# The first norm's squares summed over the blocks on TensorE, in an eight-core hybrid encoder kernel

## Chip, cores, metric

The kernel runs on all 8 cores of one Trainium2 chip. Each core gets its own copy of the inputs (a window of the 512 tokens and the weights) and writes 64 rows of the output, with no exchange between cores. The metric is the device time in microseconds (us) of the slowest of the eight cores.

## The reference, cut to what matters

Two layers on a (1, 512, 1024) float32 input. Only the start of layer 0 matters here: an RMS norm, and one wide projection of the normed rows.

```python
def rms_norm(x, g):
    xf = x.astype(jnp.float32)
    y = xf * lax.rsqrt(jnp.mean(xf * xf, axis=-1, keepdims=True) + EPS)
    return (y * g.astype(jnp.float32)).astype(x.dtype)
...
    qa, ka, va, ra, ga, qb, kb, vb = split_cols(h @ w_in, AB_SPLITS)
```

For each of the 512 tokens the norm needs the sum of 1024 squares. The kernel holds x transposed: 1024 features as 8 blocks of 128 partitions, 512 tokens along the free axis. So the sum over features is a sum over 8 blocks and then over 128 partitions.

## The kernel before, in words

Every matrix product is made of float32r parts: a tile is split into a high part (ScalarE, a copy) and a low part (VectorE, the difference), and three products (high by high, low by high, high by low: lines 1310 to 1312, helper `three`) are accumulated. A unit of weights is 128 x 1024; 25 units (u0 to u24) make the first projection. The norm's factor is not applied to x ahead of the products: the projection works on x times the gain, and the factor (`rinv`, per token along the free axis, or `rinv_col`, per token along the partitions) is applied when a result is taken out of PSUM.

The order of the first mixer is written out by hand in one table, `SEQ0`, which ScalarE, VectorE and TensorE each walk, acting only on the steps that are theirs. The steps that matter here:

- `hfN`, `hiN` (ScalarE) and `lfN`, `loN` (VectorE): high and low part of weight unit N (`lfN` and `hfN` its first half); `hhN` and `hlN`: high and low part of block N of x.
- `uN:a-b` (TensorE): the groups a to b of unit N, all three products of each. u0 and u1 run over the 8 blocks of x as these arrive; a group waits for `hl` of its block.
- `sqN` (ScalarE, `square_block`): the squares of block N, 128 x 512, into `ssq` (N = 0) or one of two buffers `sqs`.
- `addN` (VectorE, `add_square`, line 974): `ssq += sqs[N % 2]`, N = 1 to 7.
- `ssq` (TensorE, `sum_squares`): four products with one column (line 1372) give the sums with tokens on the partitions, one product with `ones` (128 x 128) as the stationary tile (line 1373) gives them along the free axis on all partitions. All in plain float32.
- `root` (ScalarE, `roots`): square roots of both, `root_col` (line 680) and `root` (line 687, in the buffer of `sqs[0]`). `rinv` (VectorE, `inverses`): their reciprocals (lines 981, 988).
- `ae0`, `ae1` (VectorE): results of u0 and u1 out of PSUM, times `rinv`; `be4` (ScalarE): results of u2 to u4, times `rinv_col`. `z0` (TensorE): the first attention scores, from `ae0` and `ae1`.

Further on, TensorE runs 4 more projections, two convolutional feed-forward parts and the second mixer; norms 1 and 2 use `square_block`, `add_square` and `sum_squares` in the same way (line 1373 again for norm 1). Loads of weights go through SyncE's queue into a ring of buffers, each waiting for VectorE to have used its buffer. Before anything else, 12 products of `ones` with `ones` (line 1378) run on TensorE.

Of the kernel before, what the change touches and what calls it, by code (L numbers as in the profile page):

```python
# [96 lines left out]
SEQ0 = """  # L97
hf0 hh0 hl0 lf0 u0:0-1 hh1 sq0 hl1 hf1 lf1 u1:0-1 u0:1-2 u1:1-2 sq1 add1 hh2 hh3 hl2 hl3 u0:2-3 u1:2-3 u1:3-4 u0:3-4
hi0 lo0 sq2 add2 hh4 hl4 hh5 hl5 hi1 lo1 u0:4-5 u1:4-5 u0:5-6 sq3 add3 sq4 hh6 hh7 hl6 hl7 u0:6-7 u1:5-6 u0:7-8
u1:6-7 u1:7-8 add4 hi2 lo2 add5 u2:0-8 sq5 sq6 add6 hi3 sq7 hi4 lo3 add7 ssq root rinv u3:0-8 lo4 u4:0-8 be4.0 hi5  # L100
lo5 lo6 ae0 hi6 hi7 ae1 lo7 z0 be4.1 be4.2 be4 hi8 gt u5:0-2 sig0 gtc lo8 gz gabs z1 u5:2-3 left0 turn0 u5:3-6 u5:6-8
cp0 glog u6:0-4 sig1 ae5 gs u6:4-8 gexp ae6 left1 z2 gd sig2 gkd lo9 hi9 turn1 z3 gdec hi10 lo10 left2 u7:0-3 sig3
u7:3-8 left3 u8:0-8 hi11 hi12 u9:0-8 cp1 turn2 hi13 lo11 u10:0-8 be10.0 be10.1 u11:0-5 be10.2 be10 hi14 pv0 lo12 lo13
lo14 u11:5-8 cp2 turn3 ae11 hi15 u12:0-3 cp3 lo15 oh0 ol0 pv1 u12:3-8 oh1 u13:0-8 hi16 u14:0-8 hi17 u15:0-8 hi18 lo16
ol1 lo17 be15.0 be15.1 be15.2 be15 u16:0-4 hi19 gkv0 lo18 u16:4-8 gst0 lo19 u17:0-2 hi20 ae16 u17:2-8 gkv1 lo20
u18:0-3 ae17 hi21 z4 lo21 gst1 u18:3-8 sig4 hi22 z5 u19:0-1 ae18 left4 lo22 u19:1-8 sig5 u20:0-1 ae19 go0 left5 turn4
goc0 gsq0 lo23 gnm0 u20:1-2 cp4 hi23 gn0 gln0 u20:2-7 turn5 cp5 go1 pv2 goc1 gsq1 gn1 oh2 u20:7-8 gln1 u21:0-3 ae20
ol2 z6 u21:3-8 sig6 u22:0-6 hi24 hi25 u22:6-8 z7 sig7 left6 ae21 gnm1 hi26 ae22 turn6 u23:0-6 lo24 silu0 u23:6-8
left7 u24:0-6 cp6 hi27 ae23 gow0 turn7 lo25 lo26 u24:6-8 cp7 goh0 hi28 pv3 ae24 gol0 lo27 silu1 gow1 lo28 goh1 oh3
gol1 ol3  # L110
""".split()
# [83 lines left out]
def trunk(nc, xT, w_mix0, w_mix1, w_up, w_up1, w_down0, small, wg2, bias, w_down1, gain_row, out):  # L195
    ctx = ExitStack()
    with ctx:
# [754 lines left out]
        def _(dve):  # L952
# [16 lines left out]
            def add_square(norm, c):  # L969
                tokens = norm_n(norm)  # L970
                dve.wait_ge(sq_ready, norm * KC + c + 1)
                if c >= 2:
                    dve.wait_ge(ssq_added, norm * ADDS + c - 1)
                v.tensor_tensor(ssq[:, 0:tokens], ssq[:, 0:tokens], sqs[c % 2][:, 0:tokens], ALU.add).then_inc(ssq_added, 1)

            def inverses(norm):
# [2 lines left out]
                if norm == 0:
                    dve.wait_ge(root_col_done, 1)  # L980
                    v.reciprocal(rinv_col[:, :], root_col[:, :]).then_inc(rinv_col_ready, 1)
                elif norm == 2:
# [849 lines left out]
```

## Time and profile before

| | |
|---|---|
| median of 3 runs | 492.42 us (492.32 to 493.12) |
| the profiled execution's own time | 492.96 us |
| its span, slowest core (core 0) | 490.5 us |
| spans of cores 1 to 7 | 487.1, 488.7, 488.6, 489.8, 488.6, 489.5, 488.6 us |
| busy on core 0: TensorE matmul, weight load | 460.9 us (94%), 377.7 us |
| busy on core 0: VectorE, ScalarE, GpSimd | 347.6 us (71%), 322.1 us (66%), 18.7 us |

The span is from a core's first to its last instruction; what lies around it is 2.5 us in the profiled execution. Times in the rows are counted from the span's start of the core named. PE is TensorE's matmul, PEld its weight load, DVE VectorE, ACT ScalarE, POOL GpSimd. A plain float32 product shows as two records on PE, a float32r product as one. Matmuls are pipelined and their ends are modelled, so the start of the next one is the better mark. PEclk is the granted share of TensorE's 2.4 GHz: 1.00 is 2.4 GHz, 0.50 is 1.2 GHz.

### The profile page before, as it was taken

To read this page: it belongs to the slowest core of one execution; us is meant where nothing else is said; L and a number is where in the kernel's file an instruction comes from. 1 tells how busy PE (TensorE), PEld (TensorE's weight loads), DVE (VectorE), ACT (ScalarE), POOL (GpSimd) and SP (SyncE) were. 2 spreads that over 40 slices of the span, in tenths; PEclk is the share of its full clock that TensorE was granted. 3 is DMA by queue.
4 is the path that set the end of the run, shared out by engine and by line. 5 is a ranking of instruction groups with operands and counts; after the bars stand their busy time and mean duration, and the time that the engine had idled before them with its cause. 6 is when DMAs were issued, how large, how long until landed. Compare 5 with 4: busy or idle time off the path is not lost.

```text
span 490.5 us, 7668 instructions; the slowest of 8 cores (487.1 to 490.5 us)
## 1 busy us (share of the span) xinstructions
PE 460.9 (94%) x2847; PEld 377.7 (77%) x2847; DVE 347.6 (71%) x619; ACT 322.1 (66%) x537; POOL 18.7 (4%) x40
## 2 busy tenths in 40 slices
PE   6899999999999896899999999999998899999994
PEld 5786788888788896799999999999787455555431
DVE  2856661324846876999999998777796679887312
ACT  4938944313479725888888886556686699886322
POOL 4001110000203000000000000000000000000000
PEclk8799999999999997999999999999999999999998
DMA  7996032222320498999655565899997474999930
GB/s 186 339 290 213 0 126 90 87 86 82 103 76 20 130 318 306 301 349 309 222 157 157 160 173 146 262 310 340 329 332 259 167 237 144 336 312 340 344 138 21
DMA packets 30870, 101.71 MB, mean 207 GB/s; under 512 B 3489, under 2 KB 4658, under 8 KB 30834
## 3 DMA queue, kind: packets, MB, share of 16 engines
q1 hardware_dynamic: 30466, 100.37, 63.8%
q10 hardware_dynamic: 368, 0.87, 0.6%
q8 instruction: 22, 0.36, 0.3%
q14 instruction: 14, 0.11, 0.1%
HBM read 100.96 MB, written 0.26 MB: 206 GB/s over the span
## 4 chain that ended last, share of the span: by engine, by line
PE 75%; DVE 11%; ACT 6%; issue 4%; DMA 2%; POOL 1%; SPq 0%; DVEq 0%; POOLq 0%; ACTq 0%
PE ps L1317 22%; PE ps L1310 10%; PE ps L1319 10%; PE ps L1312 10%; PE ps L1311 10%; DVE w_lo L966 4%; PE ps L1699 4%; PE ps L1554 3%; DMA xv<-xT 2%; ACT w_hi L660 2%; POOL sbG L637 1%; DVE rinv L988 1%; PE ps L1395 1%; PE ps L1461 1%; PE ps L1671 1%
## 5 line engine op out<-in xcount | busy, mean ns | idle before, releaser
L966 DVE TENSOR_TENSOR w_lo<-w_raw,w_hi 128x1024 fp32r<-128x1024 f32 (+2 forms) x160 | 180.2, 1154 | 52.7 <-ACT w_hi L660 52.4
L660 ACT ACTIVATE w_hi<-w_raw 128x1024 fp32r<-128x1024 f32 (+2 forms) x160 | 155.2, 997 | 42.7 <-PE ps L1312 37.2
L1317 PE MATMUL ps<-h_parts,w_hi 128*128 128x388 f32 x336 | 98.6, 364 | 2.0 <-DVE us L1137 1.2
L1319 PE MATMUL ps<-h_parts,w_lo 128*128 128x194 f32 x336 | 85.2, 254 | 0.0
L1317 PEld LDWEIGHTS ps<-h_parts,w_hi 128*128 128x128 f32 x336 | 63.4, 189 | 2.7 <-DVE us L1137 1.4
L1319 PEld LDWEIGHTS ps<-h_parts,w_lo 128*128 128x128 f32 x336 | 64.3, 191 | 0.0
L1317 PE MATMUL ps<-y,w_hi 128*128 128x384 f32 x176 | 50.5, 361 | 0.0
L1319 PE MATMUL ps<-y,w_lo 128*128 128x192 f32 x176 | 44.0, 250 | 0.0
L1310 PE MATMUL ps<-h_hi,w_hi 128*128 128x194 f32 (+1 forms) x112 | 38.4, 343 | 4.5 <-DVE w_lo L1015 2.8
L1310 PE MATMUL ps<-w_hi,h_parts 128*66 128x512 f32 (+1 forms) x102 | 41.8, 410 | 0.0
L1311 PE MATMUL ps<-w_lo,h_parts 128*66 128x512 f32 (+1 forms) x102 | 38.5, 377 | 0.0
L1312 PE MATMUL ps<-w_hi,h_parts 128*66 128x512 f32 (+1 forms) x102 | 38.3, 376 | 0.0
L1310 PE MATMUL ps<-w_hi,h_hi 128*128 128x512 f32 (+1 forms) x96 | 35.0, 365 | 1.4 <-DVE w_lo L966 0.9
L1312 PE MATMUL ps<-h_hi,w_lo 128*128 128x194 f32 (+1 forms) x112 | 36.0, 322 | 0.0
L1311 PE MATMUL ps<-h_lo,w_hi 128*128 128x194 f32 (+1 forms) x112 | 35.8, 320 | 0.0
L1312 PE MATMUL ps<-w_hi,h_lo 128*128 128x512 f32 (+1 forms) x96 | 34.2, 356 | 0.0
L1311 PE MATMUL ps<-w_lo,h_hi 128*128 128x512 f32 (+1 forms) x96 | 34.2, 356 | 0.0
L1319 PEld LDWEIGHTS ps<-y,w_lo 128*128 128x128 f32 x176 | 33.6, 191 | 0.0
L1317 PEld LDWEIGHTS ps<-y,w_hi 128*128 128x128 f32 x176 | 33.0, 188 | 0.0
L1148 DVE SCALAR_TENSOR_TENSOR cv<-us,par,cv 128x192 f32<-128x192 f32 x88 | 31.0, 420 | 0.0
L1310 PEld LDWEIGHTS ps<-h_hi,w_hi 128*128 128x128 f32 x112 | 22.4, 200 | 7.9 <-DVE w_lo L1015 3.7
L1267 DVE SCALAR_TENSOR_TENSOR cv<-ps,par,cv 128x64 f32<-128x64 f32 x88 | 17.9, 275 | 13.2 <-ACT cv L911 13.2
(249 smaller groups left out, 776.8 us busy)
## 6 DMA issues: line engine op xcount, KB each, us to landing
w_raw<-w_up SPq DMA_DIRECT2D x88, 512.0 KB, 8.5
w_raw<-w_mix SPq DMA_DIRECT2D x51, 512.0 KB, 7.8
w_raw<-w_down SPq DMA_DIRECT2D x22, 512.0 KB, 7.9
w_raw<-w_down SPq DMA_DIRECT2D x16, 384.0 KB, 3.5
w_raw<-w_down SPq DMA_DIRECT2D x16, 320.0 KB, 3.1
xv<-xT SPq DMA_DIRECT2D x3, 512.0 KB, 11.3
w_raw<-w_mix SPq DMA_DIRECT2D x4, 256.0 KB, 8.3
x<-xT SPq DMA_DIRECT2D x2, 388.0 KB, 11.6
```

Of the source, the lines that this page charges most:

```text
L637: g.affine_select(out=sbG[i % 2][:, own], in_=sbG[i % 2][:, own], compare_op=ALU.is_gt, fill=0.0, base=first, pattern=[[-1, P]], channel_m ...
L660: s.activation(w_hi[split_slot(u)][:, 0:cols], w_raw[raw_slot(u)][:, 0:cols], ACT.Copy).then_inc(w_hi_ready, 1)
L966: v.tensor_tensor(w_lo[split_slot(u)][:, 0:cols], w_raw[raw_slot(u)][:, 0:cols], w_hi[split_slot(u)][:, 0:cols].bitcast(F32), ALU.subtract ...
L1148: v.scalar_tensor_tensor(acc, us[i % 2][:, k, HALO - back:WIN0 - back], tap(0, 2 * i + k, 2 - back), acc, ALU.mult, ALU.add).then_inc(conv ...
L1267: v.scalar_tensor_tensor(acc, ut_ps(i, k)[:, HALO - back:WIN2 - back], tap(1, GT * i + k, 2 - back), acc, ALU.mult, ALU.add).then_inc(tap1 ...
L1310: mm(dst, w[0], m[0], start=first, stop=False, skip_group_check=shared)
L1311: mm(dst, w[0], m[1], start=False, stop=False, skip_group_check=shared)
L1312: return mm(dst, w[1], m[0], start=False, stop=last, skip_group_check=shared)
L1317: mm(ps[:, bank, 0:2 * n], w[0], hi_lo.rearrange("p a t -> p (a t)"), start=first, stop=False, skip_group_check=True)
L1319: return mm(ps[:, bank, 0:n], w[1], hi_lo[:, 0, :], start=False, stop=last, skip_group_check=True)
L1554: ins = mm(dst, h_whole[:, k, :], w_raw[raw_slot(u)][:, k * T:(k + 1) * T], start=False, stop=k == WHOLE_KC - 1)
L1699: ins = mm(ps[rows, B_FIN + n, :], y1[:, k, :], w_raw[raw_slot(U_DN1 + k)][:, half(n)], start=False, stop=k >= FC - 2, skip_group_check=True)
```

## The change

In norm 0 only, the seven additions on VectorE are gone. Each block's squares are now multiplied with `ones` on TensorE as soon as they are there (step `saN`), eight float32 products of 512 columns accumulated in one PSUM bank. The squares go round three buffers (`ssq`, `sqs[0]`, `sqs[1]`), and ScalarE waits before the fourth and later squares for the product that read the buffer. The sums with tokens on the partitions are no longer made from the squares: step `rc` turns the finished root (one partition, 128 tokens at a time) into a column by four products with a 1 x 1 tile, and VectorE takes the reciprocal of these out of PSUM, after `rinv` instead of before it. Norms 1 and 2 are as before.

```diff
-hf0 hh0 hl0 lf0 u0:0-1 hh1 sq0 hl1 hf1 lf1 u1:0-1 u0:1-2 u1:1-2 sq1 add1 hh2 hh3 hl2 hl3 u0:2-3 u1:2-3 u1:3-4 u0:3-4
-hi0 lo0 sq2 add2 hh4 hl4 hh5 hl5 hi1 lo1 u0:4-5 u1:4-5 u0:5-6 sq3 add3 sq4 hh6 hh7 hl6 hl7 u0:6-7 u1:5-6 u0:7-8
-u1:6-7 u1:7-8 add4 hi2 lo2 add5 u2:0-8 sq5 sq6 add6 hi3 sq7 hi4 lo3 add7 ssq root rinv u3:0-8 lo4 u4:0-8 be4.0 hi5
+hf0 hh0 hl0 lf0 u0:0-1 hh1 sq0 hl1 hf1 lf1 u1:0-1 sa0 u0:1-2 u1:1-2 sq1 hh2 hh3 hl2 hl3 u0:2-3 sa1 u1:2-3 u1:3-4
+u0:3-4 hi0 lo0 sq2 hh4 hl4 hh5 hl5 hi1 lo1 u0:4-5 sa2 u1:4-5 u0:5-6 sq3 sq4 hh6 hh7 hl6 hl7 u0:6-7 sa3 u1:5-6 sa4
+u0:7-8 u1:6-7 u1:7-8 hi2 lo2 u2:0-8 sq5 sq6 hi3 sq7 hi4 lo3 sa5 sa6 sa7 root rc rinv u3:0-8 lo4 u4:0-8 be4.0 hi5 lo5
...
+        def squares0(c):
+            return (ssq, sqs[0], sqs[1])[c % 3]
...
-                if c >= 3:
-                    act.wait_ge(ssq_added, norm * ADDS + c - 2)
                 tokens = norm_n(norm)
-                dst = ssq if c == 0 else sqs[c % 2]
+                if norm == 0:
+                    if c >= 3:
+                        act.wait_ge(sq_summed, c - 2)
+                    dst = squares0(c)
...
-                act.wait_ge(ssq_done, norm + 1)
-                if norm == 0:
-                    s.activation(root_col[:, 0:TT], ps[:, B_SSQ - 1, 0:TT], ACT.Sqrt, scale=1.0 / D,
-                                 bias=eps_col[:, 0:1]).then_inc(root_col_done, 1)
-                elif norm == 2:
+                if norm:
+                    act.wait_ge(ssq_done, norm)
+                else:
+                    act.wait_ge(sq_summed, KC)
+                if norm == 2:
...
+                if norm == 0:
+                    dve.wait_ge(root_col_done, 1)
+                    v.reciprocal(rinv_col[:, :], ps[:, B_SSQ - 1, 0:TT]).then_inc(rinv_col_ready, 1)
...
-                if name == "ssq":
-                    sum_squares(0)
+                if name == "sa":
+                    pe.wait_ge(sq_ready, i + 1)
+                    mm(ps[:, B_SSQ, :], ones[:, :], squares0(i)[:, :], start=i == 0, stop=i == KC - 1,
+                       skip_group_check=True).then_inc(sq_summed, 1)
+                elif name == "rc":
+                    pe.wait_ge(root_done, 1)
+                    for n, (start, many) in enumerate(NORM_COLS[0]):
+                        ins = mm(ps[0:many, B_SSQ - 1, n:n + 1], root[0:1, start:start + many], ones[0:1, 0:1],
+                                 start=True, stop=True)
+                    ins.then_inc(root_col_done, 1)
```

How the instructions of TensorE stand in the changed kernel at the place of the first two products (rows of u0 have w_hi0 or w_lo0, rows of u1 w_hi1 or w_lo1; the code there is 8 lines further down):

```order
L1320 MATMUL ps<-h0_hi,w_lo1 128x194
L1396 MATMUL ps<-ssq,ones 128x512 [waits sq_ready]
L1318 MATMUL ps<-h0_hi,w_hi0 128x512 [waits lo_ready]
L1319 MATMUL ps<-h0_lo,w_hi0 128x512
L1320 MATMUL ps<-h0_hi,w_lo0 128x512
...
L1396 MATMUL ps<-sq0,ones 128x512 [waits sq_ready]
L1318 MATMUL ps<-h0_hi,w_hi1 128x194 [waits lo_ready]
```

Five such rows now stand between the groups of u0 and u1, where before the groups followed one another.

TensorE between the end of unit u2 and the start of u3, first before, then changed:

```order
L1312 MATMUL ps<-w_hi2,h0_lo 128x272
L1372 MATMUL ps<-ones,ssq 128x1 x4
L1373 MATMUL ps<-ssq,ones 128x512
L1310 MATMUL ps<-w_hi3,h0_hi 128x272
```

```order
L1320 MATMUL ps<-w_hi2,h0_lo 128x272
L1396 MATMUL ps<-sq1,ones 128x512 [waits sq_ready]
L1396 MATMUL ps<-ssq,ones 128x512 [waits sq_ready]
L1396 MATMUL ps<-sq0,ones 128x512 [waits sq_ready]
L1401 MATMUL ps<-ones,sq0 128x1 [waits root_done]
L1401 MATMUL ps<-ones,sq0 128x1 x3
L1318 MATMUL ps<-w_hi3,h0_hi 128x272 [waits w_lo_ready]
```

Three products of 512 columns stand there instead of one, and the four small ones now come behind a wait for ScalarE's root.

VectorE from the last part of x to the take-out of u0, in the changed kernel:

```order
L1019 SCALAR_TENSOR_TENSOR h0_lo<-xv,par,h0_hi 128x512 x2
L974 TENSOR_TENSOR w_lo2<-w_raw2,w_hi2 128x1024
L974 TENSOR_TENSOR w_lo3<-w_raw3,w_hi3 128x1024
L993 RECIPROCAL rinv<-sq0 128x512
L997 RECIPROCAL rinv_col<-ps 128x4
L974 TENSOR_TENSOR w_lo0<-w_raw4,w_hi0 128x1024
L974 TENSOR_TENSOR w_lo1<-w_raw5,w_hi1 128x1024
L974 TENSOR_TENSOR w_lo2<-w_raw6,w_hi2 128x1024
L1038 TENSOR_TENSOR kbT<-ps,rinv 128x512
```

The additions that stood between the first three rows are gone, and the small reciprocal has moved behind the large one.

## Rows read from the trace of the kernel before

**Rows 1.** Spans and granted clock, cores 0 and 6.
```profile
core 0: 490.5 us, clock 0.979
...
core 6: 489.5 us, clock 0.983
```
**Rows 2.** Timeline of PE, core 0, u0 and u1: start, duration, instruction, idle time and releaser.
```profile
10.58 0.41 PE L1312 MATMUL ps<-h_hi,w_lo 128*128 128x194 f32 x1
10.79 0.68 PE L1310 MATMUL ps<-h_hi,w_hi 128*128 128x512 f32 x1
...
14.55 0.80 PE L1310 MATMUL ps<-h_hi,w_hi 128*128 128x512 f32 x1 [1.64 <-DVE h_lo L1011]
...
22.83 0.31 PE L1310 MATMUL ps<-w_hi,h_hi 128*128 128x272 f32 x1
```
**Rows 3.** Timeline of PE, core 0, from the sums to the first scores.
```profile
27.39 0.95 PE L1372 MATMUL ps<-ones,ssq 128*128 128x1 f32 x8
28.20 1.10 PE L1373 MATMUL ps<-ssq,ones 128*128 128x512 f32 x2
...
29.27 0.29 PE L1311 MATMUL ps<-w_lo,h_hi 128*128 128x272 f32 x1
29.39 0.28 PE L1312 MATMUL ps<-w_hi,h_lo 128*128 128x272 f32 x1
...
34.70 0.39 PE L1310 MATMUL ps<-w_hi,h_hi 128*128 128x272 f32 x1 [0.87 <-DVE w_lo L966]
...
38.20 1.12 PE L1395 MATMUL ps<-kbT,qbT 128*128 128x512 f32 x2 [0.21 <-DVE qbT L1036]
39.17 0.81 PE L1396 MATMUL ps<-kbT,qbT 128*128 128x384 f32 x2
```
**Rows 4.** Timeline of DVE, core 0, the last addition to the take-out of u1.
```profile
24.41 0.68 DVE L974 TENSOR_TENSOR ssq<-ssq,sq 128x512 f32<-128x512 f32 x1
29.64 0.18 DVE L981 RECIPROCAL rinv_col<-root_col 128x4 f32<-128x4 f32 x1 [4.54 <-ACT root_col L680]
30.22 3.35 DVE L988 RECIPROCAL rinv<-sq 128x512 f32<-128x512 f32 x1 [0.40 <-ACT sq L687]
33.49 3.43 DVE L966 TENSOR_TENSOR w_lo<-w_raw,w_hi 128x1024 fp32r<-128x1024 f32 x3
```
**Rows 5.** Instructions that touch ssq, core 0: durations min/median/max in ns.
```profile
L974 DVE TENSOR_TENSOR ssq<-ssq,sq x7: 683/686/693, 9.9 to 24.4; 128x512 f32<-128x512 f32 x7
```
**Rows 6.** Timeline of ACT, core 0, the two roots.
```profile
29.34 0.26 ACT L680 ACTIVATE root_col<-ps,eps_col 128x4 f32<-128x4 f32 x1 [3.87 <-PE ps L1373]
29.50 0.68 ACT L687 ACTIVATE sq<-ps,eps_col 128x512 f32<-128x512 f32 x1
```
**Rows 7.** Windows, PE, core 0: us, busy (count), PEclk, DMA share, GB/s.
```profile
10.00:15.00 5.00, 3.32 (x10) 0.50 0.98 354
15.00:20.00 5.00, 5.00 (x20) 0.61 1.04 306
20.00:30.00 10.00, 10.00 (x71) 1.00 1.00 340
```
**Rows 8.** The same windows, PE, core 6.
```profile
10.00:15.00 5.00, 4.83 (x17) 0.50 1.02 278
15.00:20.00 5.00, 5.00 (x26) 0.91 1.02 316
```
**Rows 9.** Timeline of PE, core 6: last idle time in u1, then u2, the sums, the scores.
```profile
10.17 0.53 PE L1310 MATMUL ps<-h_hi,w_hi 128*128 128x194 f32 x1 [1.40 <-DVE w_lo L1015]
...
20.58 0.40 PE L1310 MATMUL ps<-w_hi,h_hi 128*128 128x272 f32 x1
...
26.03 1.10 PE L1373 MATMUL ps<-ssq,ones 128*128 128x512 f32 x2
...
36.03 1.13 PE L1395 MATMUL ps<-kbT,qbT 128*128 128x512 f32 x2 [0.21 <-DVE qbT L1036]
```
**Rows 10.** Timeline of PE, core 0, norm 1's sum.
```profile
185.98 0.86 PE L1373 MATMUL ps<-ssq,ones 128*128 128x194 f32 x2 [1.64 <-DVE ssq L974]
```
**Rows 11.** Timeline of PE, core 6, norm 1's sum.
```profile
183.78 0.60 PE L1373 MATMUL ps<-ssq,ones 128*128 128x194 f32 x2 [1.64 <-DVE ssq L974]
```

More of the change, by code:

```diff
@@ L97 @@
 SEQ0 = """
-hf0 hh0 hl0 lf0 u0:0-1 hh1 sq0 hl1 hf1 lf1 u1:0-1 u0:1-2 u1:1-2 sq1 add1 hh2 hh3 hl2 hl3 u0:2-3 u1:2-3 u1:3-4 u0:3-4
-hi0 lo0 sq2 add2 hh4 hl4 hh5 hl5 hi1 lo1 u0:4-5 u1:4-5 u0:5-6 sq3 add3 sq4 hh6 hh7 hl6 hl7 u0:6-7 u1:5-6 u0:7-8
-u1:6-7 u1:7-8 add4 hi2 lo2 add5 u2:0-8 sq5 sq6 add6 hi3 sq7 hi4 lo3 add7 ssq root rinv u3:0-8 lo4 u4:0-8 be4.0 hi5
-lo5 lo6 ae0 hi6 hi7 ae1 lo7 z0 be4.1 be4.2 be4 hi8 gt u5:0-2 sig0 gtc lo8 gz gabs z1 u5:2-3 left0 turn0 u5:3-6 u5:6-8
-cp0 glog u6:0-4 sig1 ae5 gs u6:4-8 gexp ae6 left1 z2 gd sig2 gkd lo9 hi9 turn1 z3 gdec hi10 lo10 left2 u7:0-3 sig3
@@ L103 @@
[L103 to L107, printed above, removed]
@@ L108 @@
-ol2 z6 u21:3-8 sig6 u22:0-6 hi24 hi25 u22:6-8 z7 sig7 left6 ae21 gnm1 hi26 ae22 turn6 u23:0-6 lo24 silu0 u23:6-8
-left7 u24:0-6 cp6 hi27 ae23 gow0 turn7 lo25 lo26 u24:6-8 cp7 goh0 hi28 pv3 ae24 gol0 lo27 silu1 gow1 lo28 goh1 oh3
-gol1 ol3
+hf0 hh0 hl0 lf0 u0:0-1 hh1 sq0 hl1 hf1 lf1 u1:0-1 sa0 u0:1-2 u1:1-2 sq1 hh2 hh3 hl2 hl3 u0:2-3 sa1 u1:2-3 u1:3-4
+u0:3-4 hi0 lo0 sq2 hh4 hl4 hh5 hl5 hi1 lo1 u0:4-5 sa2 u1:4-5 u0:5-6 sq3 sq4 hh6 hh7 hl6 hl7 u0:6-7 sa3 u1:5-6 sa4
+u0:7-8 u1:6-7 u1:7-8 hi2 lo2 u2:0-8 sq5 sq6 hi3 sq7 hi4 lo3 sa5 sa6 sa7 root rc rinv u3:0-8 lo4 u4:0-8 be4.0 hi5 lo5
@@ new lines @@
+lo6 ae0 hi6 hi7 ae1 lo7 z0 be4.1 be4.2 be4 hi8 gt u5:0-2 sig0 gtc lo8 gz gabs z1 u5:2-3 left0 turn0 u5:3-6 u5:6-8 cp0
+glog u6:0-4 sig1 ae5 gs u6:4-8 gexp ae6 left1 z2 gd sig2 gkd lo9 hi9 turn1 z3 gdec hi10 lo10 left2 u7:0-3 sig3 u7:3-8
+left3 u8:0-8 hi11 hi12 u9:0-8 cp1 turn2 hi13 lo11 u10:0-8 be10.0 be10.1 u11:0-5 be10.2 be10 hi14 pv0 lo12 lo13 lo14
+u11:5-8 cp2 turn3 ae11 hi15 u12:0-3 cp3 lo15 oh0 ol0 pv1 u12:3-8 oh1 u13:0-8 hi16 u14:0-8 hi17 u15:0-8 hi18 lo16 ol1
+lo17 be15.0 be15.1 be15.2 be15 u16:0-4 hi19 gkv0 lo18 u16:4-8 gst0 lo19 u17:0-2 hi20 ae16 u17:2-8 gkv1 lo20 u18:0-3
@@ L111 @@
+ae17 hi21 z4 lo21 gst1 u18:3-8 sig4 hi22 z5 u19:0-1 ae18 left4 lo22 u19:1-8 sig5 u20:0-1 ae19 go0 left5 turn4 goc0
+gsq0 lo23 gnm0 u20:1-2 cp4 hi23 gn0 gln0 u20:2-7 turn5 cp5 go1 pv2 goc1 gsq1 gn1 oh2 u20:7-8 gln1 u21:0-3 ae20 ol2 z6
+u21:3-8 sig6 u22:0-6 hi24 hi25 u22:6-8 z7 sig7 left6 ae21 gnm1 hi26 ae22 turn6 u23:0-6 lo24 silu0 u23:6-8 left7
+u24:0-6 cp6 hi27 ae23 gow0 turn7 lo25 lo26 u24:6-8 cp7 goh0 hi28 pv3 ae24 gol0 lo27 silu1 gow1 lo28 goh1 oh3 gol1 ol3
 """.split()
@@ L359, in trunk @@
         ssq_done = sem("ssq_done")
+        sq_summed = sem("sq_summed")
         root_col_done = sem("root_col_done")
@@ L662, in square_block @@
             def square_block(norm, c, src):
-                if c >= 3:
-                    act.wait_ge(ssq_added, norm * ADDS + c - 2)
                 tokens = norm_n(norm)
-                dst = ssq if c == 0 else sqs[c % 2]
+                if norm == 0:
[3 more added lines that the diff above has]
+                else:
+                    if c >= 3:
+                        act.wait_ge(ssq_added, (norm - 1) * ADDS + c - 2)
+                    dst = ssq if c == 0 else sqs[c % 2]
                 s.activation(dst[:, 0:tokens], src, ACT.Square).then_inc(sq_ready, 1)
@@ L677, in roots @@
                 tokens = norm_n(norm)
-                act.wait_ge(ssq_done, norm + 1)
-                if norm == 0:
-                    s.activation(root_col[:, 0:TT], ps[:, B_SSQ - 1, 0:TT], ACT.Sqrt, scale=1.0 / D,
-                                 bias=eps_col[:, 0:1]).then_inc(root_col_done, 1)
-                elif norm == 2:
+                if norm:
+                    act.wait_ge(ssq_done, norm)
+                else:
+                    act.wait_ge(sq_summed, KC)
+                if norm == 2:
                     for n, (_, many) in enumerate(NORM_COLS[norm]):
@@ L972, in add_square @@
                 if c >= 2:
-                    dve.wait_ge(ssq_added, norm * ADDS + c - 1)
+                    dve.wait_ge(ssq_added, (norm - 1) * ADDS + c - 1)
                 v.tensor_tensor(ssq[:, 0:tokens], ssq[:, 0:tokens], sqs[c % 2][:, 0:tokens], ALU.add).then_inc(ssq_added, 1)
@@ L978, in inverses @@
                 tokens = norm_n(norm)
[L979 to L982, printed above, removed]
+                if norm == 2:
                     dve.wait_ge(root_col_done, 2)
@@ L1369, in sum_squares @@
                 tokens = norm_n(norm)
-                pe.wait_ge(ssq_added, ADDS * (norm + 1))
+                pe.wait_ge(ssq_added, ADDS * norm)
                 for n, (start, many) in enumerate(NORM_COLS[norm]):
```

## Prediction

> **What bounds the kernel now.** I read the summary of engines first (TensorE is busy for 94% of the span), then the timelines of TensorE, VectorE and ScalarE over the first 40 us, since the change lies there, then the windows with the granted clock, and last the same on other cores, because the time is that of the slowest of eight. The reader should see four things.
>
> First, TensorE is what everything waits for from u2 on. On core 0 it starts u2 at 22.83 [rows 2], reaches the sums at 27.39 and goes on with u3 behind them [rows 3]. Only two gaps follow until the first scores: 0.87 us before u4 and 0.21 us before z0 [rows 3].
>
> Second, VectorE's additions hold nobody up. The last ends at 24.41 + 0.68 = 25.09 [rows 4], and TensorE comes to the sums at 27.39 [rows 3]. VectorE then stands idle for 4.54 us until the small root is there [rows 4].
>
> Third, in u0 and u1 TensorE has gaps while x arrives: on core 0 1.64 us before 14.55 [rows 2], on core 6 the last one, 1.40 us, ends at 10.17 [rows 9]. Both cores run at the lower clock level there: PEclk is 0.50 from 10 to 15 us [rows 7, 8]. From 15 to 20 us it is 0.61 on core 0 and 0.91 on core 6, so the level rose (0.61 - 0.5) / 0.5 x 5 = 1.1 us and 4.1 us before 20: at 18.9 and at 15.9. Core 0 still had a gap at 14.55; core 6 had been busy since 10.17.
>
> Fourth, lateness in this stage is carried on unchanged. From the wide sum of norm 0 to that of norm 1 core 0 takes 185.98 - 28.20 = 157.78 us [rows 3, 10], core 6 takes 183.78 - 26.03 = 157.75 us [rows 9, 11], though core 0 was 2.2 us later.
>
> **The price of one product.** The instruction of the wide sum is the very one that is added: 128 x 128 `ones`, 512 columns, float32. It starts at 28.20, and u3's second matmul starts at 29.27, and these follow one another every 0.12 us, so u3's first began at 29.15: 0.95 us [rows 3]. The scores' product of 512 columns shows 39.17 - 38.20 = 0.97 us, but starts from idle; taking off a start-up of some 0.11 us leaves 0.86 us [rows 3]. The new products stand in a running stream, between these two ends; I take 0.90 us at 2.4 GHz, and twice that at 1.2 GHz. The Trainium skill, "Perfetto Trace Analysis", section "Engine Utilization", halves the array's rate for FP32_LOW_HIGH, which is an estimate of 0.43 us for 512 columns at 2.4 GHz and would make the sum below +2.1 us on core 6 instead of +5.9. The trace does not agree: 0.95 us [rows 3]. Rival 3 is the case in which something near it holds for the added products.
>
> **Removed.** VectorE: seven additions of 0.69 us [rows 5], the last of them ended 2.3 us before anybody wanted it. Worth 0 while TensorE is later than VectorE. TensorE: the four small products and the wide one, 29.15 - 27.39 = 1.76 us [rows 3]. ScalarE: the small root, ahead of the large one by 29.50 - 29.34 = 0.16 us [rows 6].
>
> **Added between the groups of u0 and u1: sa0 to sa4.** TensorE does 5 x 0.90 = 4.5 us more work in terms of the full clock. On a core whose clock rises at the same moment and that has no gap behind sa0, u2 starts 4.5 us later: whatever runs at the lower level runs until the same moment, and all that is pushed beyond it is done at 2.4 GHz. That is core 6: sa0 stands after 10.17, its last gap. Core 0 gets part of it back. Its gap of 1.64 us is filled by sa0, worth 0.8 us of full-clock work, since it lay at the lower level. And its stream would then be unbroken from 10.04 on, as core 6's is from 10.17, so I let its clock rise where core 6's does, 3.0 us earlier, worth 1.5 us. Core 0: 4.5 - 0.8 - 1.5 = +2.2 us. ScalarE's new waits (squares 3 to 7 behind sa0 to sa4) can make it late by up to a product or two, with the last parts of x queued behind squares 4; TensorE is itself late by as much at that point, so I cost it at 0, and by one product, 0.9 us, at worst.
>
> **Added behind u2: sa5 to sa7.** 3 x 0.90 = 2.7 us for the 1.76 us removed: +0.94 us.
>
> **From there to z0.** Before, from 29.15 to 38.20: 9.05 us, with both gaps, since VectorE is on the path (`rinv` 3.35 us, three low parts 3.43 us [rows 4]). After, TensorE must wait for the root ahead of `rc`: the drain to 29.32 (0.17 us), 0.02 us to ScalarE, 0.68 us of root [rows 6], 0.1 us back, together about 0.97 us; then four small products, 28.20 - 27.39 = 0.81 us by those before [rows 3]; then u3 and u4 with no gap, 9.05 - 0.87 - 0.21 less some 0.25 us of a drain and a restart = 7.72 us. That makes 9.50 us. VectorE meanwhile: 0.87 us to the root's end, then 38.20 - 30.18 = 8.02 us as before [rows 3, 6], and 0.15 us for the small reciprocal that now stands behind the large one: 9.04 us, hidden by TensorE for the first time. So +0.45 us. The 0.87 us gap at u4 goes, but what is late next is TensorE itself.
>
> **Sum.** Core 6: 4.5 + 0.94 + 0.45 = +5.9 us, span 489.5 + 5.9 = 495.4. Core 0: 2.2 + 0.94 + 0.45 = +3.6 us, 494.1 [rows 1]. By this core 6 becomes the slowest, 4.9 us above 490.5. The profiled execution took 492.96 us, so 497.9; it lay 0.54 us above the median of the runs shown, so **497.3 us**, 1.0% slower. With a product at 0.86 or 0.95 us the same sum gives 497.0 or 497.7.
>
> **Rivals.**
>
> 1. *Less, because gaps take more.* If most cores come out as core 0 does (a gap filled, the clock up earlier), the slowest is +3.6 us on 490.5: 494.1, time 492.42 + 3.6 = 496.0. For it: core 0 is the slowest now. Against: core 6 has no gap left to fill, and one such core is enough. 0.12.
> 2. *More.* ScalarE's waits cost the 0.9 us above, or the clock level falls once more on the slowest core. From norm 1's sum to the end core 6 took 489.5 - 183.8 = 305.7 us and core 0 304.5 us [rows 1, 10, 11], so 1.2 us of luck lies in the rest. 499.0. 0.10.
> 3. *Half price.* If a product in a running stream took half of the 0.90 us, 0.45 us, since the next tile's load and the last one's drain overlap it, core 6 would be at 8 x 0.45 - 1.76 + 0.45 = +2.3 us, 491.8, which is 1.3 us above core 0 now, time 493.7: slower by 0.26%. Against it stand both rows of 512 columns, 0.95 and 0.97 us apart from what follows [rows 3]. 0.04.
> 4. *VectorE's relief pays (faster).* If VectorE's chain of additions set when the sums are made, seven additions of 0.69 us taken out [rows 5] would bring the roots and all behind them up to 4.8 us forward, with the products hidden in TensorE's waits: 487.6 us. The chain of waits does run over VectorE from 30.22 to z0. It decides only if the last addition ends after TensorE reaches the sums; it ended 2.3 us ahead of that. 0.03.
> 5. *Taken up later (no change).* Some later wait swallows the 5 us. Against: the two cores' equal 157.8 us. 0.03.
>
> **How the numbers follow.** My forecast has 0.68. A measurement of this kernel can tell about 0.2%, 1 us, from no change. Slower by more: 0.68 + 0.12 + 0.10 + 0.04 = 0.94; within: 0.03; faster: 0.03. The range reaches down to rival 1 with a product at 0.86 us and another half a microsecond of gaps filled, 495.2, and up to rival 2 with a product at 0.95 us, 499.4. It leaves out rivals 3 to 5 and the tails.
>
> **What would show it.** Right: eight products of about 0.9 us each at 2.4 GHz, those before some 16 us at twice that; u2 starting near 25 us on most cores; idle time of about 0.8 us on TensorE before the small products, released by ScalarE's root; no gap before u4; the span from norm 1's sum to the end as before. Wrong: products at 0.43 us; u2 at 20 to 22 us; a gap before u4 or z0 as large as before; or norm 1's sum less than 4 us later than before on cores such as 6.

## The result, and the profile after

| | before | changed |
|---|---|---|
| median | 492.41 us (492.32 to 493.12, 4 runs) | 498.15 us (496.89 to 498.23, 4 runs) |
| the profiled execution's own time | 492.96 us | 498.21 us |
| its span, slowest core | 490.5 us (core 0) | 496.2 us (core 6) |
| busy on that core: TensorE matmul | 460.9 us | 468.0 us |

The ratio is 1.0101, with a 95% interval from 1.0083 to 1.0119: the changed kernel is slower by 1%. That ratio stands for 5.0 us (4.1 to 5.9), and the two medians lie 5.7 us apart. Here and for the experiments, times and ratios are of executions in which neither group of four cores as a whole showed a lower clock than the other.

Spans of the slowest core and of core 0, which was the slowest before [rows 1]:

```profile
core 0: 494.3 us, clock 0.987
...
core 6: 496.2 us, clock 0.980
```

TensorE on core 6 from its last idle time in u0 and u1 to the start of u2, which answers to the first two of [rows 9] (start, duration, instruction, idle time before it and releaser; L1396 is the new product):

```profile
9.50 0.79 PE L1318 MATMUL ps<-h_hi,w_hi 128*128 128x512 f32 x1 [3.45 <-DVE w_lo L1023]
...
11.53 1.96 PE L1396 MATMUL ps<-ssq,ones 128*128 128x512 f32 x2
...
16.09 1.02 PE L1396 MATMUL ps<-sq,ones 128*128 128x512 f32 x2
...
24.98 0.31 PE L1318 MATMUL ps<-w_hi,h_hi 128*128 128x272 f32 x1
```

Nothing between 9.50 and 24.98 shows an idle time. The kernel before had one of 1.40 us, which ended at 10.17, and began u2 at 20.58 [rows 9]. So u2 starts 4.40 us later. It is the same on the others: in the changed kernel no core has TensorE idle between 11 us and the wait for the root, where before six of the eight still had gaps behind 11 us, of 0.3 to 1.6 us in all.

The same core, the products behind u2, the wait for the root, and the first scores:

```profile
29.53 1.02 PE L1396 MATMUL ps<-sq,ones 128*128 128x512 f32 x2
30.39 1.02 PE L1396 MATMUL ps<-ssq,ones 128*128 128x512 f32 x2
31.25 1.02 PE L1396 MATMUL ps<-sq,ones 128*128 128x512 f32 x2
33.05 1.05 PE L1401 MATMUL ps<-ones,sq 1*128 1x1 f32 x8 [0.78 <-ACT sq L695]
34.02 0.39 PE L1318 MATMUL ps<-w_hi,h_hi 128*128 128x272 f32 x1
...
41.69 1.02 PE L1411 MATMUL ps<-kbT,qbT 128*128 128x512 f32 x2
```

Starts are the marks to read: 30.39 - 29.53 = 31.25 - 30.39 = 0.86 us for a product, though each row says 1.02. The 0.78 us ahead of the small products is new. The idle times before u4 and before z0 [rows 3, 9] are gone. z0 starts 41.69 - 36.03 = 5.66 us later.

Norm 1's sum, which answers to [rows 11]:

```profile
189.40 0.60 PE L1381 MATMUL ps<-ssq,ones 128*128 128x194 f32 x2 [1.64 <-DVE ssq L982]
```

It lies 189.40 - 183.78 = 5.62 us later, and 147.71 us behind z0, where it was 147.75 us before. All of the loss is made ahead of z0, and none of it is given back up to norm 1.

VectorE on core 6 behind its last low part of x, which answers to [rows 4]:

```profile
33.03 3.35 DVE L993 RECIPROCAL rinv<-sq 128x512 f32<-128x512 f32 x1 [7.55 <-ACT sq L695]
36.30 0.12 DVE L997 RECIPROCAL rinv_col<-ps 128x4 f32<-128x4 f32 x1
36.34 3.46 DVE L974 TENSOR_TENSOR w_lo<-w_raw,w_hi 128x1024 fp32r<-128x1024 f32 x3
39.72 0.68 DVE L1038 TENSOR_TENSOR kbT<-ps,rinv 128x512 f32<-128x512 f32 x1
```

VectorE now stands idle for 7.55 us ahead of `rinv`, where core 0 had 4.54 and 0.40 us before [rows 4]. VectorE was relieved of 4.8 us in a place where it had been waiting anyway.

ScalarE on core 6, the squares that wait for a product, and the root:

```profile
17.14 0.63 ACT L676 ACTIVATE sq<-xv 128x512 f32<-128x512 f32 x1 [2.39 <-PE ps L1396]
...
22.64 0.63 ACT L676 ACTIVATE ssq<-xv 128x512 f32<-128x512 f32 x1 [1.94 <-PE ps L1396]
...
32.31 0.69 ACT L695 ACTIVATE sq<-ps,eps_col 128x512 f32<-128x512 f32 x1 [5.32 <-PE ps L1396]
```

ScalarE does wait for the buffers, by up to 2.39 us, and the last two parts of x come behind that wait. TensorE shows no idle time from it: it was itself behind.

The granted clock on core 6 (windows of PE: us, busy and count, PEclk, DMA share, GB/s), which answers to [rows 8]:

```profile
8.00:10.00 2.00, 0.50 (x1) 0.69 1.07 331
10.00:12.00 2.00, 2.00 (x7) 0.50 0.97 252
12.00:14.00 2.00, 2.00 (x4) 0.50 0.97 320
14.00:16.00 2.00, 2.00 (x8) 0.60 1.01 279
16.00:18.00 2.00, 2.00 (x12) 1.00 0.99 377
```

The clock is back at 2.4 GHz (0.6 - 0.5) / 0.5 x 2 = 0.4 us before 16, at 15.6, where it was 15.9 before [rows 8]. The first product, at 11.53, fell in the part at 1.2 GHz; its row says 1.96 us, and one at 2.4 GHz says 1.02.

### The profile page after: what moved, and what is told of

Read it like the earlier page. It is cut to its first block, busy times and chain, and to the rows that moved or that the text cites. A ratio compares the mean times of both kernels' runs of the same rounds, so it can differ in the third digit from the quotient of the medians.

```text
span 496.2 us, 7682 instructions; the slowest of 8 cores (493.1 to 496.2 us)
## 1 busy us (share of the span) xinstructions
PE 468.0 (94%) x2861; PEld 380.1 (77%) x2861; DVE 343.6 (69%) x612; ACT 322.0 (65%) x536; POOL 18.4 (4%) x40
## 4 chain that ended last, share of the span: by engine, by line
PE 78%; DVE 9%; ACT 6%; issue 3%; POOL 1%; DMA 1%; DVEq 0%; POOLq 0%; ACTq 0%; SPq 0%
PE ps L1325 22%; PE ps L1318 11%; PE ps L1319 10%; PE ps L1320 10%; PE ps L1327 10%; PE ps L1715 4%; DVE w_lo L974 4%; PE ps L1570 3%; ACT w_hi L663 2%; PE ps L1396 2%; POOL sbG L640 1%; DMA w_raw<-w_mix 1%; PE ps L1411 1%; PE ps L1477 1%; PE ps L1687 1%
## 5 line engine op out<-in xcount | busy, mean ns | idle before, releaser
L1318 PE MATMUL ps<-h_hi,w_hi 128*128 128x194 f32 (+1 forms) x112 | 40.0, 357 | 3.4 <-DVE w_lo L1023 3.4
```

The source lines that it names most:

```text
L1318: mm(dst, w[0], m[0], start=first, stop=False, skip_group_check=shared)
```

## The experiments

The theory: the cost is TensorE's own work in a stage that the change turned from one that waits for x into one that waits for TensorE, plus the new wait for the root; VectorE's additions had cost nothing. The main rival at this point: the products are mostly hidden, and what costs is the new order (ScalarE's waits, the clock).

All that the twelve experiments and the two kernels showed, from one profiled execution each. u2 is its start (mean over the eight cores, and the range); "u2 to z0" is the time from there to the first scores; "fell" counts the cores whose clock was at 1.2 GHz for some time between 8 and 18 us, and those where it fell once more behind the sums, before z0. A median is that of 3 to 12 executions. The ratio is to runs of the kernel before that were taken along with the experiment, and their medians were 492.68 to 493.21 us, so it is the ratio that compares, and not the difference to 492.41.

| | u2, us | u2 to z0, us | latest z0 | fell | median, us | ratio to before, 95% |
|---|---|---|---|---|---|---|
| before | 20.42 (19.64 to 22.83) | 15.4 | 38.20 | 8, 0 | 492.41 | 1 |
| changed | 23.97 (22.99 to 24.98) | 16.7 | 41.69 | 8, 0 | 498.15 | 1.0101 (1.0083 to 1.0119) |
| e1_double | 28.41 (27.55 to 29.56) | 19.3; 20.8 | 49.84 | 8, 3 | 505.03 | 1.0235 (1.0206 to 1.0264) |
| e2_fp32r | 21.93 (20.39 to 23.98) | 14.8; 16.3 | 40.31 | 8, 4 | 495.36 | 1.0042 (1.0025 to 1.0059) |
| e3_last_three | 20.38 (19.81 to 20.76) | 16.7; 18.2 | 38.64 | 8, 1 | 494.23 | 1.0028 (1.0012 to 1.0043) |
| e4_no_adds | 20.85 (20.28 to 21.59) | 15.4 | 36.94 | 8, 0 | 493.12 | 1.0011 (0.9987 to 1.0034) |
| e5_rc_late | 24.60 (23.47 to 25.07) | 15.8 | 40.91 | 8, 0 | 496.69 | 1.0064 (1.0046 to 1.0082) |
| e6_before_lo4_first | 21.53 (19.93 to 23.29) | 14.2 | 37.51 | 8, 0 | 491.79 | 0.9978 (0.9952 to 1.0004) |
| e7_after_warm | 23.41 (22.05 to 24.86) | 16.7; 18.2 | 43.09 | 4, 2 | 498.46 | 1.0093 (1.0068 to 1.0118) |
| e8_before_warm | 20.76 (19.16 to 21.90) | 15.4 | 37.28 | 3, 0 | 492.79 | 1.0000 (0.9982 to 1.0017) |
| e9_fp32r_rc_late | 21.61 (19.72 to 23.25) | 14.0 | 37.25 | 7, 0 | 492.47 | 0.9991 (0.9976 to 1.0007) |
| e10_warm_rc_late | 22.03 (21.71 to 22.54) | 15.8 | 38.38 | 0, 0 | 497.04 | 1.0077 (1.0052 to 1.0103) |
| e11_fp32r_rc_late_warm | 20.67 (19.60 to 21.43) | 14.0 | 35.39 | 1, 0 | 492.28 | 0.9982 (0.9967 to 0.9997) |
| e12_before_lo4_warm | 20.90 (19.65 to 22.39) | 14.2 | 36.62 | 7, 0 | 492.71 | 0.9994 (0.9967 to 1.0021) |

The latest z0 of a profiled execution does not order the medians by itself: it is one execution, and the rest of the span differs too. From norm 1's sum to the end core 1 of the kernel before took 487.1 - 183.06 = 304.0 us, core 2 of e10 493.1 - 185.63 = 307.5 us. On the mean of the eight cores, though, it is all but the same: from z0 to the end 453.1 to 453.8 us in all fourteen kernels, 453.1 before and 453.7 changed. What a kernel loses ahead of z0 it keeps.

### e1_double: every product made twice

```diff
                     pe.wait_ge(sq_ready, i + 1)
+                    mm(ps[:, B_SSQ - 1, :], ones[:, :], squares0(i)[:, :], start=True, stop=True)
                     mm(ps[:, B_SSQ, :], ones[:, :], squares0(i)[:, :], start=i == 0, stop=i == KC - 1,
```

> Changed kernel with each of the eight products of squares made twice, the first into a bank that nobody reads at that time. Theory (the time of the change is TensorE's work, 0.86 us a product, in a stage where TensorE sets the end): 8 x 0.86 = 6.9 us on the changed kernel's 498.1, so 505.0, and u2 on every core about 4.3 us later still. Rival (the change costs by its new waits, ScalarE's on the buffers and TensorE's on the root, and the products themselves are mostly hidden): under 2 us more, below 500.2.

TensorE on core 6, the first pair that lies wholly at 2.4 GHz, the last product, the small ones and z0:

```profile
15.39 1.02 PE L1396 MATMUL ps<-sq,ones 128*128 128x512 f32 x2
16.25 1.02 PE L1397 MATMUL ps<-sq,ones 128*128 128x512 f32 x2
...
36.53 1.02 PE L1397 MATMUL ps<-sq,ones 128*128 128x512 f32 x2
38.33 1.05 PE L1402 MATMUL ps<-ones,sq 1*128 1x1 f32 x8 [0.78 <-ACT sq L695]
...
46.98 1.02 PE L1412 MATMUL ps<-kbT,qbT 128*128 128x512 f32 x2
```

Each further product is paid in full. Five more between u0 and u1 move the mean u2 by 28.41 - 23.97 = 4.44 us, where 5 x 0.86 = 4.30; three more behind u2 move z0 by 46.98 - 27.70 = 19.28 against 16.70, so 2.58 = 3 x 0.86. The time was 505.03 us, as the theory had it, and not under 500.2.

### e2_fp32r: the same products in float32r

```diff
+        ones_r = sb("ones_r", [P, P], F32R)
...
-            return (ssq, sqs[0], sqs[1])[c % 3]
+            return oc_flat[:, (c % 3) * T:(c % 3 + 1) * T]
...
+            s.activation(ones_r[:, :], ones[:, :], ACT.Copy)
...
-                    mm(ps[:, B_SSQ, :], ones[:, :], squares0(i)[:, :], start=i == 0, stop=i == KC - 1,
+                    mm(ps[:, B_SSQ, :], ones_r[:, :], squares0(i)[:, :], start=i == 0, stop=i == KC - 1,
```

> Changed kernel with the same eight products in float32r: the squares are written as float32r into a buffer that is free then, and multiplied with ones in float32r; all waits stay. The squares are rounded by that. Theory: a float32r product of 512 columns costs 0.23 us by the rows of u0, so 8 x (0.86 - 0.23) = 5.0 us less, 493.1. Rival (the waits are what costs): 497 or more.

The time, 495.36 us, lies between the two. The mean u2 came 2.04 us earlier than in the changed kernel, not 5 x 0.63 = 3.15, since on five cores TensorE again had gaps while x arrived, later than 15 us. TensorE on core 0:

```profile
25.54 0.85 PE L1399 MATMUL ps<-oc,ones_r 128*128 128x512 f32 x3
27.17 1.05 PE L1404 MATMUL ps<-ones,sq 1*128 1x1 f32 x8 [0.78 <-ACT sq L697]
...
37.32 1.02 PE L1414 MATMUL ps<-kbT,qbT 128*128 128x512 f32 x2
```

The three products take 0.85 us together, the last one's drain in it, where three in float32 took 3 x 0.86 = 2.58. On four cores u2 to z0 is 14.8 us, 1.9 less than in the changed kernel, as expected of them. On the other four, core 0 among them, it is 16.3. The windows of PE there say why; first core 0:

```profile
26.00:28.00 2.00, 1.22 (x10) 1.00 1.01 328
28.00:30.00 2.00, 2.00 (x11) 0.59 0.96 322
30.00:32.00 2.00, 2.00 (x11) 0.55 0.87 278
32.00:34.00 2.00, 2.00 (x18) 1.00 1.03 313
```

and core 1, where it did not happen:

```profile
28.00:30.00 2.00, 2.00 (x18) 1.00 1.04 307
30.00:32.00 2.00, 2.00 (x18) 1.00 0.87 244
```

Directly behind the wait for the root the granted clock of core 0 fell to 1.2 GHz for some 3 us, which costs 1.5 us. The work is the same on both cores. On core 4 that met a late u2 (23.98 us, behind gaps of 1.11 and 1.54 us while x arrived), and z0 came at 40.31. So the price of a product was right, and a cost appeared that neither side had named. e9 and e10 follow it up.

### e3_last_three: only the products behind u2

```diff
                 if name == "sa":
+                    if i < 5:
+                        continue
                     pe.wait_ge(sq_ready, i + 1)
-                    mm(ps[:, B_SSQ, :], ones[:, :], squares0(i)[:, :], start=i == 0, stop=i == KC - 1,
+                    mm(ps[:, B_SSQ, :], ones[:, :], squares0(i)[:, :], start=i == 5, stop=i == KC - 1,
```

(ScalarE's root waits for three products, and its squares for no product.)

> Changed kernel without the first five products, those among the groups of u0 and u1; only the last three, behind u2, are left, and ScalarE waits on no product. The sum lacks the squares of blocks 0 to 4. Theory: 5 x 0.86 = 4.3 us less than the changed kernel, 493.8, with u2 starting where it does before the change. Rival (what costs is the place behind u2: the wait for the root ahead of the small products, 0.78 us, and what follows): less than 1 us less, above 497.

494.23 us. u2 is back where it was before (mean 20.38 against 20.42 us), and u2 to z0 is 16.7 us on seven cores, all of the changed kernel's. So the two parts of the cost stand apart: sa0 to sa4 cost 23.97 - 20.38 = 3.6 us on the mean core, what is behind u2 costs 16.70 - 15.37 = 1.33 us. (The edit takes ScalarE's waits away together with the five products. That the products are what costs is shown by e1, and by TensorE's having no gap there in the changed kernel.) On core 5 the clock fell behind the root's wait (18.2 us), which made it the last to reach z0.

### e4_no_adds: the kernel before without its additions

```diff
                 elif name == "add":
-                    add_square(0, i)
+                    continue
```

(The waits of `square_block` and `sum_squares` for the additions now count squares.)

> Kernel before without the seven additions on VectorE; the sum is that of block 0 alone, TensorE waits for the last square instead of the last addition. Theory (the additions were hidden behind TensorE): no change, 492.4 within 0.5 us. Rival (VectorE's relief is worth something that the products then overpay): 1 to 4.8 us faster than before.

493.12 us, a ratio of 1.0011 (0.9987 to 1.0034): no change. TensorE on core 0:

```profile
26.33 1.10 PE L1378 MATMUL ps<-ssq,ones 128*128 128x512 f32 x2
...
32.83 0.39 PE L1312 MATMUL ps<-w_hi,h_hi 128*128 128x272 f32 x1 [0.87 <-DVE w_lo L968]
...
36.33 1.13 PE L1400 MATMUL ps<-kbT,qbT 128*128 128x512 f32 x2 [0.21 <-DVE qbT L1038]
```

Both gaps of [rows 3] are there to the hundredth, and u2 to z0 is 15.37 us as before. VectorE's 4.8 us of additions were free, so taking them away could bring nothing.

### e5_rc_late: no product waits for the root

```diff
-u0:7-8 u1:6-7 u1:7-8 hi2 lo2 u2:0-8 sq5 sq6 hi3 sq7 hi4 lo3 sa5 sa6 sa7 root rc rinv u3:0-8 lo4 u4:0-8 be4.0 hi5 lo5
+u0:7-8 u1:6-7 u1:7-8 hi2 lo2 u2:0-8 sq5 sq6 hi3 sq7 hi4 lo3 sa5 sa6 sa7 root lo4 rinv u3:0-8 rc u4:0-8 be4.0 hi5 lo5 rcol
```

(`rcol` is VectorE's small reciprocal, which stood in `rinv`.)

> Changed kernel with rc (the four small products that wait for the root) moved behind u3 on TensorE, its small reciprocal behind the low part of unit 5 on VectorE, and the low part of unit 4 ahead of the large reciprocal, in VectorE's idle time. Theory (between the sums and z0 TensorE sets the end once its wait for the root is there): the wait of 0.78 us and its restart go, z0 comes 1.0 us earlier, 497.1. Rival (VectorE's chain root, rinv, low parts is still what z0 waits for): no change, 498.1, with a gap ahead of z0 in place of the wait.

TensorE on core 3:

```profile
30.93 1.02 PE L1396 MATMUL ps<-sq,ones 128*128 128x512 f32 x2
...
36.41 1.05 PE L1401 MATMUL ps<-ones,sq 1*128 1x1 f32 x8
...
40.51 1.02 PE L1411 MATMUL ps<-kbT,qbT 128*128 128x512 f32 x2
```

The small products start without idle time, and u2 to z0 is 15.84 us on all cores: 16.70 - 15.84 = 0.86 us was the price of the wait with its drain and restart. The time, 496.69 us, is 1.5 us below the changed kernel's. That is 0.5 us more than was expected; the runs of the changed kernel differ by more among themselves (496.89 to 498.23).

### e6_before_lo4_first: the kernel before, one low part earlier

```diff
-u1:6-7 u1:7-8 add4 hi2 lo2 add5 u2:0-8 sq5 sq6 add6 hi3 sq7 hi4 lo3 add7 ssq root rinv u3:0-8 lo4 u4:0-8 be4.0 hi5
+u1:6-7 u1:7-8 add4 hi2 lo2 add5 u2:0-8 sq5 sq6 add6 hi3 sq7 hi4 lo3 add7 ssq root lo4 rinv u3:0-8 u4:0-8 be4.0 hi5
```

> Kernel before with one step moved: VectorE makes the low part of unit 4 ahead of its reciprocals, in the 4.5 us in which it waits for the root. Theory (before, VectorE's chain from the root to z0 is on the path by the two gaps of 0.87 and 0.21 us): both gaps go, 1.1 us faster than before, 491.3. Rival (the gaps are covered by something else that z0 waits for, ScalarE's high parts): no change.

VectorE on core 3, the part of w that u4 waits for and what follows:

```profile
23.61 1.22 DVE L966 TENSOR_TENSOR w_lo<-w_raw,w_hi 128x1024 fp32r<-128x1024 f32 x1
27.79 0.18 DVE L981 RECIPROCAL rinv_col<-root_col 128x4 f32<-128x4 f32 x1 [2.96 <-ACT root_col L680]
```

The low part fits into VectorE's idle time ahead of the root, the gap at u4 is gone, and u2 to z0 is 14.24 us, 1.13 us less. The expectation had both gaps go; the one before z0 stayed, at 0.20 to 0.22 us, and the gap at u4 was worth more than its 0.87 us. The ratio is 0.9978 (0.9952 to 1.0004): the median is 491.79 us, but the interval includes 1, so a gain is likely and not shown. (The profiled execution is no typical one. It took 494.88 us, and on its core 2 the clock fell a second time, from 18.7 to 22 us, within u1.) So the gap that the changed kernel closed could be closed without a product.

### e7_after_warm and e8_before_warm: 17 products of ones ahead instead of 12

```diff
-        WARM_UP = 12
+        WARM_UP = 17
```

> Changed kernel with 17 products of ones at the start instead of 12, so that TensorE's idle time before the first group is some 2 us shorter. Theory (in the changed kernel TensorE has work from its first group on, so the lower clock level costs it half of its time there): where the level no longer falls, 4 to 6 us at 1.2 GHz become 2 to 3 us at 2.4 GHz, 495.6; the granted clock tells on which cores. Rival (the start is bound by the arrival of x in this kernel too): within 0.5 us of 498.1.

> Kernel before with 17 products of ones at the start instead of 12. Theory (before, most cores wait for x in u0 and u1 and start u2 near 20 us whatever their clock, and only a core whose clock rises late, as core 0 in the profile, is later): the slowest core gains 1 to 2 us at most, 491.4, most cores start u2 at 19.7 to 20.5 as before. Rival (TensorE's clock sets the stage here as well): 2 to 3 us faster, 490.

Both theories missed: 498.46 and 492.79 us, no gain on either kernel. For the changed kernel the time is the rival's, but not for the rival's reason. In the changed kernel the clock held on four cores, and there u2 started at 22.05 to 22.91 us; on the other four it fell as ever, and u2 started some 2 us later, at 23.98 to 24.86, and the time is the slowest core's. On cores 4 and 7 it fell behind the root's wait too. Windows of PE, core 7:

```profile
32.00:34.00 2.00, 1.22 (x10) 1.00 1.03 333
34.00:36.00 2.00, 2.00 (x14) 0.81 0.58 222
36.00:38.00 2.00, 2.00 (x10) 0.50 0.03 10
38.00:40.00 2.00, 2.00 (x15) 0.84 0.24 51
```

The window with 1.22 us of work holds the wait; within 3 us of it the clock is down, and z0 came at 43.09. In e8 five cores held the clock. They started u2 at 19.16 to 21.20 us (mean 20.26), the three that fell at 21.35 to 21.90 (mean 21.58). So the clock counts in the kernel before too, by 1.3 us against 2.1 us in e7 (means 22.37 and 24.46). Part of what it gives is lost in waits for x: behind 14 us each of the five cores of e8 still has gaps of 0.4 to 1.7 us in all, and no core of e7 has any.

### e9_fp32r_rc_late and e10_warm_rc_late: is it the wait that the clock falls after?

e9 has the edits of e2 and of e5, e10 those of e7 and of e5.

> Two edits already tried apart, together: the eight products in float32r, and no product that waits for the root (rc behind u3, lo4 ahead of rinv, the small reciprocal behind lo5). In e2 four cores stood at 14.8 us from u2 to z0, and four at 16.3, with a granted clock of 0.5 in some window between 28 and 36 us, just behind the wait for the root. Theory (that idle time of 0.8 us and the one-column products behind it are what the clock falls after): without them no core shows a clock under 0.9 between 26 and 38 us, u2 to z0 is 13.9 us on every core, and with u2 at 20 to 24 us as in e2 the slowest z0 is 2.4 us ahead of e2's: 495.4 - 2.4 = 493.0 us. Rival (the fall has nothing to do with that wait): some cores fall between 26 and 38 us as before, u2 to z0 is 15.3 us or more on them, and the time is 494.5 us or more.

> The changed kernel with 17 products of ones ahead, as e7, and without a product that waits for the root, as e5. In e7 cores 4 and 7 fell to a granted clock of 0.5 between 32 and 40 us, behind the wait for the root, and took up to 18.2 us from u2 to z0. Theory (the wait is what the fall follows): no core shows a clock under 0.9 between 26 and 40 us, u2 to z0 is 15.8 us on all eight, u2 starts at 22 to 25 us as in e7, and the slowest z0 lies at 40.7 us, 1.0 us ahead of the changed kernel's: 497.1 us. Rival (the fall comes without a wait too): at least one core falls there, with 17 us or more from u2 to z0, and the time stays at 498 us or more.

On the fall both came out by the theory: no core of either shows a clock below 1.00 between 20 and 40 us, and u2 to z0 is the same on all eight, 14.0 and 15.8 us. The times are near what was expected, 492.47 us against 493.0 and 497.04 against 497.1. For e10 that agreement says little of the start: its latest z0 is 38.38 us where 40.7 was expected, as all eight cores held the clock, and this execution took 495.03 us, the shortest of four (495.03 to 498.06). That of e5, where the clock fell early on all eight, took 497.04. Eight cores without a fall are also weak evidence by themselves, as the changed kernel has eight too; the count over all kernels stands in the last section. TensorE on core 7 of e9:

```profile
27.81 0.86 PE L1399 MATMUL ps<-oc,ones_r 128*128 128x512 f32 x3
...
33.14 1.05 PE L1404 MATMUL ps<-ones,sq 1*128 1x1 f32 x8
...
37.25 1.02 PE L1414 MATMUL ps<-kbT,qbT 128*128 128x512 f32 x2
```

And windows of PE on core 5 of e10:

```profile
32.00:34.00 2.00, 2.00 (x18) 1.00 1.05 336
34.00:36.00 2.00, 2.00 (x17) 1.00 0.86 263
36.00:38.00 2.00, 2.00 (x18) 1.00 0.96 256
```

e9 undoes the whole loss, with the squares still summed on TensorE, in float32r: ratio 0.9991 (0.9976 to 1.0007).

### e11_fp32r_rc_late_warm and e12_before_lo4_warm: the best of both sides

e11 is e9, e12 is e6, each with 17 products of ones ahead.

> As e9 (products in float32r, no product that waits for the root), with 17 products of ones ahead instead of 12. In e9 seven cores ran at 1.2 GHz for a part of 8 to 18 us and started u2 at 20.8 to 23.3 us, the eighth held 2.4 GHz and started it at 19.7; from u2 to z0 all took 14.0 us. In e10, with 17, all eight held 2.4 GHz. Theory (TensorE's work in u0 and u1 at the lower clock is what is left of the cost): most cores start u2 at 19.7 to 21 us, one or two that fall all the same at 23, u2 to z0 is 14.0 us on all, and the slowest z0 lies up to 1.5 us ahead of e9's 37.25: 491.0 to 492.5 us, so at or just below the kernel before. Rival (17 products keep the clock up only by chance): as in e8, several cores fall between 8 and 18 us, the slowest u2 stays at 23 us, and the time is e9's 492.5 us or more.

> The kernel before with lo4 ahead of rinv, as e6, and 17 products of ones ahead, as e8: what the same two rearrangements give without any product of squares. Theory (with VectorE's additions u2 starts when x has arrived, at 19.2 to 21.9 us in e8 whatever the clock, and u2 to z0 is 14.24 us as in e6): the slowest z0 lies at 35.5 to 36.1 us, 1 us or so ahead of e11's or level with it, and the time is e6's 491.9 us, within 0.5. Rival (the additions on VectorE do cost something once the other waits are gone): it is slower than e11 by 1 us or more.

e11 stands at 492.28 us, ratio 0.9982 (0.9967 to 0.9997), e12 at 492.71 us, 0.9994 (0.9967 to 1.0021). e11's interval just excludes 1, but its gain of 0.9 us is within what was called no change. Its clock fell on one core, and its latest z0 lies at 35.39, 1.9 us ahead of e9's, though the median is only 0.2 us lower. Of e12 the expected z0 missed: the clock fell on seven cores, u2 reached 22.39 us and z0 36.62. The two are not told apart, and neither is shown to beat e6, whose gain isn't certain either. Moving the squares' sum to TensorE can be made to cost nothing that these runs could measure, with the squares rounded to float32r. It isn't shown to bring anything.

## Why the prediction was right, and where it was not

The forecast was 497.3 us with a range of 495.2 to 499.4 and 0.94 for slower; 498.15 us came. Its mechanism holds, with one step that missed (u2 on most cores). Term by term:

- **The price of a product**, taken as 0.90 us between 0.86 and 0.95: 0.86 us at 2.4 GHz, the lower end. The Trainium skill, "FP8 and Floating Point Precision", section "TensorE Precision Notes", says that true float32 takes 4 passes through the array, an estimate of 512 x 4 / 2.4 GHz = 0.853 us. The trace agrees, with 0.86. The half price of rival 3, and the estimate of 0.43 us beside it, do not hold for plain float32: the products of e2 took under 0.3 us, but they were float32r.
- **Additions cost 0**: shown by e4, and by 7.55 us of idle time ahead of `rinv` after the change.
- **sa0 to sa4, +4.5 us on core 6**: +4.40. In work at the full clock, from u1's first group to u2: before (15.9 - 10.17) / 2 + 20.58 - 15.9 = 7.55 us, after, from 10.94, (15.6 - 10.94) / 2 + 24.98 - 15.6 = 11.71 us, so 4.16 us more, for five products at 4.3. The rest of the +4.40 is a start 0.77 us later, half of which counts, less 0.15 us for a clock that rose 0.3 us earlier.
- **Core 0, +2.2 us**: +1.48 (22.83 to 24.31). Its windows show 0.52 from 12 to 14 us and 1.00 behind it, so the clock rose at 13.9, 5.0 us earlier than before [rows 7], where 3.0 was forecast.
- **u2 near 25 us on most cores**: this step missed. The range is 22.99 to 24.98, with a mean of 23.97. I had let the clock rise at 15.9 us as on core 6; on cores 2, 3, 4 and 5 the window from 12 to 14 us shows 0.67 to 0.90 and the one behind it 1.00, so it rose before 14. The slowest core was as forecast, and it sets the time. That it was core 6 again is luck: in the four executions the slowest core was 6, 1, 3 and 4, and core 6 took 496.2, 492.8, 496.0 and 491.8 us. What was foreseen is that one core of eight would have a late clock and no gap left to fill. On the mean core five products cost 3.55 us at u2, not 4.3, and z0 came 4.86 us later (35.81 to 40.67).
- **sa5 to sa7, +0.94 us**: 3 x 0.86 - 1.76 = +0.82.
- **From the sums to z0, 9.50 us**: 41.69 - (31.25 + 0.86) = 9.58. The wait was there (0.78 us idle, 33.05 - 32.11 = 0.94 from the last product's end to the small ones), and the gap at u4 was gone. On the six cores other than 5 and 6 u2 to z0 went from 15.37 to 16.70, +1.33 against the forecast 0.94 + 0.45 = +1.39; on cores 5 and 6 it grew by 1.25 and 1.26.
- **ScalarE's waits at 0**: 2.39 and 1.94 us of waiting on ScalarE, none of it seen as idle time on TensorE.
- **The rest carried on unchanged**: up to norm 1, yes (z0 to norm 1's sum 147.71 us, before 147.75). From there to the end core 6 took 496.2 - 189.40 = 306.8 us against 305.7: +1.1 us, the luck that rival 2 had named and I had left out of the forecast.

So core 6: forecast 495.4; z0 0.24 us earlier than that and the last part 1.1 us longer give 496.2 us. The median is 0.85 us above the forecast: 0.8 from the span, less 0.5, since what lies around it was 2.0 us and not 2.5, and the 0.54 us that I took off because the profiled execution of before lay above its median; this one, at 498.21 us, does not.

That last part shows up in windows of PE late in the span, on core 6; after:

```profile
380.00:400.00 20.00, 16.80 (x86) 0.83 0.48 150
```

and before:

```profile
380.00:400.00 20.00, 18.84 (x79) 0.91 0.70 209
```

The clock granted there was 0.83 and 0.91. No experiment touched that stage; why it differs between executions and cores stays open.

What the prediction did not see: that the new wait can be followed by a fall of the clock. Rival 2 had the clock fall once more on the slowest core, but tied it to nothing. The profile of the changed kernel shows no such fall, so I cannot say how much of the 498.15 us it makes; e1, e2, e3 and e7 show it on some of their cores.
